# Two levels of Strassen's algorithm instead of one in the up projection of the second block's feed-forward layer

**Profile.** The page is one execution under the profiler, slowest core; times in us unless marked ns, Lnnn a source line. Parts: engine busy times, 40 slices in busy tenths (PEclk is TensorE's granted clock), DMA queues, the critical chain, the costliest instruction groups (busy, mean ns, idle before and its releaser), DMA issues. The chain is left out here.

```text
span 4018.9 us, 41721 instructions
## 1 busy us (share of the span) xinstructions
PE 3777.2 (94%) x16132; PEld 1727.8 (43%) x16132; DVE 2642.6 (66%) x3525; ACT 906.7 (23%) x1740; POOL 567.5 (14%) x415
## 2 busy tenths in 40 slices
PE   7999986999998999995999999899988999999998
PEld 3444442333333444442333333444476444444443
DVE  6878857888885787866788888355543343334676
ACT  2254321111112224421211111242342100000000
POOL 1000002121211000002112111000120022222541
PEclk8999997999999999997999999999999999999999
DMA  8210447999996601065899998311011111111454
GB/s 309 77 42 1 147 153 293 346 355 351 350 346 204 228 0 43 0 231 204 316 354 349 355 346 304 94 36 32 12 45 52 55 42 42 42 42 44 181 199 167
DMA packets 186966, 682.51 MB, mean 170 GB/s; under 512 B 16657, under 2 KB 80785, under 8 KB 137617
## 3 DMA queue, kind: packets, MB, share of 16 engines
q1 hardware_dynamic: 177264, 646.27, 43.0%
q0 software_dynamic: 9504, 33.56, 3.4%
HBM read 637.83 MB, written 41.94 MB: 169 GB/s over the span
## 5 line engine op out<-in xcount | busy, mean ns | idle before, releaser
L1751 PE MATMUL ps<-w_raw,h_act 128*64 128x512 f32 x2048 | 455.2, 597 | 6.2 <-ACT h_act L1865 6.2
L1804 PE MATMUL ps<-w_down,h_act 128*128 128x512 f32 x960 | 417.2, 592 | 0.6 <-DVE h_act L1986 0.6
L1751 PE MATMUL ps<-w_t,h_act 128*64 128x512 f32 x1536 | 342.0, 594 | 0.0
L3479 PE MATMUL ps<-h_act,arena_two 128*128 128x512 f32 x704 | 313.2, 592 | 1.8 <-ACT h_act L462 1.0
L1000 DVE SCALAR_TENSOR_TENSOR y<-y,par_one 128x1024 f32<-128x1024 f32 x240 | 307.4, 1281 | 3.1
L1751 PEld LDWEIGHTS ps<-w_raw,h_act 128*64 128x64 f32 x2048 | 148.7, 138 | 299.6 <-issue 299.6
L1804 PEld LDWEIGHTS ps<-w_down,h_act 128*128 128x128 f32 x960 | 180.1, 190 | 217.6 <-issue 215.2
L1727 POOL DMA_INDIRECT x_rows<-h_act,idx x30 | 161.0, 5367 | 569.6 <-DVE h_act L2031 569.6
L3479 PE MATMUL ps<-arena_two 128*128 128x512 f32 x528 | 237.3, 592 | 0.0
L2321 PE MATMUL ps<-h_act,arena_two 128*128 128x512 f32 x544 | 235.1, 592 | 1.1 <-DVE h_act L473 1.0
L660 PE MATMUL ps<-h_act,arena_a 128*128 128x512 f32 x512 | 223.3, 596 | 9.8 <-ACT h_act L462 5.0
(11 more groups left out here) (490 smaller groups left out, 5826.4 us busy)
## 6 DMA issues: line engine op xcount, KB each, us to landing
w_raw<-in_w_gate SPq DMA_DIRECT2D x128, 1024.0 KB, 7.0
w_raw<-in_w_up SPq DMA_DIRECT2D x128, 1024.0 KB, 9.5
w_down<-in_w_down SPq DMA_DIRECT2D x128, 1024.0 KB, 8.2
arena_two<-in_ffn_w_down SPq DMA_DIRECT2D x44, 1024.0 KB, 4.8
arena_two<-in_ffn_w_up SPq DMA_DIRECT2D x22, 1024.0 KB, 5.0
arena_b<-in_w_ada SPq DMA_DIRECT2D x32, 512.0 KB, 5.2
arena_two<-in_w_in SPq DMA_DIRECT2D x21, 512.0 KB, 4.0
arena_two<-x_rows SPq DMA_DIRECT2D x20, 512.0 KB, 7.0
```

Of the source, the lines that this page charges most:

```text
L1751: last = nc.tensor.matmul(out[w * TOK:(w + 1) * TOK, :], left[:, k, :], right[:, w, k, :], start=begins and k == 0, stop=k == KH1 - 1, ski ...
L1804: last = nc.tensor.matmul(ps[:, 4 + i, :], hidT[:, k * P:(k + 1) * P], down[:, c, k % 2, i * HALF:(i + 1) * HALF], start=(k == 0), stop=(k ...
L3479: last = nc.tensor.matmul(ps[:, q % 8, :], left[:, k, :], right[k], start=k == 0, stop=k == KH - 1)
```

**Timings so far.**

| | us |
|---|---|
| time, median of 3 executions (lowest to highest) | 4015.94 (4011.93 to 4019.88) |
| span of the profiled execution | 4018.9 |
| TensorE (PE) busy in it | 3777.2 (94%) |
| DVE busy | 2642.6 (66%) |
| up stage and what precedes it from 3150.00 to 3224.00: PE busy | 69.23 of 74.00 |
| 3224.00 to 3739.27, up stage: PE, DVE, POOL, ACT busy | 515.24, 213.85, 127.42, 39.17 of 515.27 |
| 3739 to the end, down stage: PE, DVE, POOL busy | 266.24, 183.58, 104.25 of 280 |

**Task.**

```python
def conv_glu_ffn(h, w_up, conv_w, conv_b, w_down):
    gate, val = jnp.split(h @ w_up, 2, axis=-1)
    gate = causal_dwconv(gate, conv_w, conv_b)      # 3 taps along the tokens
    return (jax.nn.silu(gate) * val) @ w_down

# ... in second_block, then the last norm:
h = rms_norm_2(x, norm_ffn[l]) * (1.0 + sc2) + sh2
x = x + gt2 * conv_glu_ffn(h, ffn_w_up[l], ffn_conv_w[l], ffn_conv_b[l], ffn_w_down[l])
return rms_norm_2(x, norm_final)
```

**Patch.** The up projection goes by two levels: the seven products of a set (now 11 sets, each with two gate tiles and two value tiles) are each split again into seven, so a set has 49 small products of 2 matmuls with 256 moving columns (1078 matmuls). PE adds the outer products that share a result straight into PSUM: the eight banks become two regions of four banks (`in_z`, `in_x`), each holding the seven inner results of 256 columns, and a corner is copied out by ACT before PE adds the next product to it. The inner weight sums go to POOL, the outer weight sums from POOL to DVE, the forms of `h` at both levels are made by DVE at the start, and DVE also unfolds seven inner results into four blocks. Since these forms take the room of `hid`, the hidden tiles of all sets but the last are written to DRAM (`hid_rows`) and read back as the up stage ends. The down stage is unchanged but for names, places, its first two chunks (the order of their products) and the moment at which DVE makes their weight sums.

```diff
+INNER = (1, 2, 6, 5, 7, 3, 4)
+SLOT_OF = {1: 0, 6: 1, 7: 2, 2: 3, 3: 4, 4: 5, 5: 6}
+OPENS_BANK = (1, 2, 5, 3)
+N_IN = 7 * 2 * P
+N_FORMS, E_RING = 7, 5
+F_M1, F_M2, F_M6, F_M5, F_M7, F_M3, F_M4 = range(N_FORMS)
...
+    n_sets, final = KF // 2, KF // 2 - 1
...
+    def region(i):
+        return flat(ps[:, 4 * (i % 2):4 * (i % 2) + 4, :])[:, 0:N_IN].rearrange("p (s n) -> p s n", s=7)
+    def in_z(n):
+        return region(n + 1)
+    def in_x(n):
+        return region(n)
+    def quad(n, row, half):
+        return ff.slots[n % 2][:, half * 4:(half + 1) * 4, row * 2 * P:(row + 1) * 2 * P]
+    def left_blocks(n, kind):
+        return {F_M1: quad(n, 0, 0), F_M2: quad(n, 0, 1), F_M6: ff.s2, F_M5: ff.s1, F_M7: quad(n, 1, 0), F_M3: ff.s4, F_M4: quad(n, 1, 1)}[kind]
...
+                def spill(n):
+                    sp.wait_ge(hid_made, 4 * n + 4)
+                    for i in range(2):
+                        sp.dma_start(hid_rows[2 * n + i], ff.hid_new[i]).then_inc(spilled, 16)
+                def reload(c):
+                    sp.wait_ge(spilled, 32 * (c + 1))
+                    for i in range(2):
+                        sp.dma_start(hid[2 * c + i], hid_rows[2 * c + i]).then_inc(reloaded[c], 16)
...
+                for n in range(n_sets - 2):
+                    sp.wait_ge(m4_done, n + 1)
+                    up(n + 2)
+                    spill(n)
+                sp.wait_ge(m2_done, final + 1)
+                reload(0)
                 down(0)
-                sp.wait_ge(tapped, CONV_FF * KF)
...
+                def inner_sums(n, kind):
...
+                    nc.gpsimd.tensor_tensor(s1, a21, a22, ALU.add).then_inc(l_made, 1)
+                    pool.wait_ge(l_made, made + 1)
+                    nc.gpsimd.tensor_tensor(s2, s1, a11, ALU.subtract).then_inc(l_made, 1)
+                    nc.gpsimd.tensor_tensor(a21, a11, a21, ALU.subtract).then_inc(l_made, 1)
+                    pool.wait_ge(l_made, made + 3)
+                    nc.gpsimd.tensor_tensor(s4, a12, s2, ALU.subtract).then_inc(l_made, 1)
                 for n in range(n_sets):
-                    sums(n)
+                    pool.wait_ge(s_made, 4 * n + 4)
+                    for kind in range(N_FORMS):
+                        inner_sums(n, kind)
...
+                def outer_product(n, kind, out, begins):
+                    a11, a12, a21, a22 = quarters(left_blocks(n, kind))
+                    s1, s2, s4 = ff.ring[(N_FORMS * n + kind) % E_RING]
+                    f = ff.forms[kind]
+                    operands = {1: (a11, f["f11"]), 2: (a12, f["f21"]), 6: (s2, f["t2"]), 5: (s1, f["t1"]), 7: (a21, f["t3"]),
+                                3: (s4, f["f22"]), 4: (a22, f["t4"])}
+                    pe.wait_ge(l_made, 4 * (N_FORMS * n + kind + 1))
...
+                    for j in inner:
+                        left, right = operands[j]
+                        if n == 0 and kind == F_M6 and j == 7:
+                            pe.wait_ge(f_made, 12)
+                        opens = begins and j in OPENS_BANK
+                        for k in range(2):
+                            last = nc.tensor.matmul(out[:, SLOT_OF[j], :], left[:, k, :], right[:, k, :], start=opens and k == 0, stop=k == 1,
+                                                    skip_group_check=not opens)
+                    last.then_inc(form_done[kind], 1)
...
+                m2(0)
                 for n in range(n_sets):
-                    if n >= 2:
+                    if n:
                         m1(n)
-                    if n:
                         m2(n)
-                    m6(n)
-                    m7(n)
-                    m5(n)
-                    m3(n)
-                    m4(n)
-                done = (m1_done, m2_done, m6_done, m7_done, m5_done, m3_done, m4_done)
+                    pe.wait_ge(m1_kept, n + 1)
+                    outer_product(n, F_M6, in_z(n), False)
+                    pe.wait_ge(c11_made, n + 1)
+                    outer_product(n, F_M5, in_x(n), True)
+                    pe.wait_ge(u2_kept, n + 1)
+                    outer_product(n, F_M7, in_z(n), False)
+                    pe.wait_ge(m5_kept, n + 1)
+                    outer_product(n, F_M3, in_x(n), False)
+                    pe.wait_ge(c22_made, n + 1)
+                    outer_product(n, F_M4, in_z(n), False)
+                done = (d1_done, d2_done, d6_done, d7_done, d5_done, d3_done, d4_done)
+                pe.wait_ge(c12_made, n_sets)
+                    if r == 0:
+                        steps = [(c, kind) for kinds in ((M1, M2, M6, M7), (M5, M3, M4)) for c in range(2) for kind in kinds] + steps[14:]
...
+                def outer_sums(n):
+                    a11, a12, a21, a22 = quad(n, 0, 0), quad(n, 0, 1), quad(n, 1, 0), quad(n, 1, 1)
+                    dve.wait_ge(up_landed[n % 2], 64 * (n // 2 + 1))
+                    if n:
+                        dve.wait_ge(m5_done, n)
+                    nc.vector.tensor_tensor(ff.s1, a21, a22, ALU.add).then_inc(s_made, 1)
+                    dve.wait_ge(s_made, 4 * n + 1)
+                    nc.vector.tensor_tensor(ff.s2, ff.s1, a11, ALU.subtract).then_inc(s_made, 1)
+                    dve.wait_ge(s_made, 4 * n + 2)
+                    nc.vector.tensor_tensor(a21, a11, a21, ALU.subtract).then_inc(s_made, 1)
+                    if n:
+                        dve.wait_ge(m3_done, n)
+                    nc.vector.tensor_tensor(ff.s4, a12, ff.s2, ALU.subtract).then_inc(s_made, 1)
...
+                def corner_11(n):
+                    dve.wait_ge(m1_kept, n + 1)
+                    dve.wait_ge(m2_done, n + 1)
+                    nc.vector.tensor_tensor(ff.snap_ab[:, 0], ff.snap_ab[:, 0], in_x(n), ALU.add).then_inc(c11_made, 1)
+                def corner_22(n):
+                    dve.wait_ge(m5_kept, n + 1)
+                    dve.wait_ge(m7_done, n + 1)
+                    nc.vector.tensor_tensor(ff.snap_c, ff.snap_c, in_z(n), ALU.add).then_inc(c22_made, 1)
+                def corner_12(n):
+                    dve.wait_ge(u2_kept, n + 1)
+                    dve.wait_ge(m3_done, n + 1)
+                    nc.vector.tensor_tensor(ff.snap_ab[:, 1], ff.snap_ab[:, 1], in_x(n), ALU.add).then_inc(c12_made, 1)
...
+                def gate_blocks(n):
+                    dve.wait_ge(c11_made, n + 1)
+                    dve.wait_ge(c12_made, n + 1)
+                    s = [ff.snap_ab[:, :, i, :] for i in range(7)]
+                    g0, g1 = (x[:, edge:].rearrange("p (o q n) -> p o q n", o=2, q=2) for x in g)
+                    plus(g0[:, :, 0, :], s[0], s[3])
+                    after(plus(s[0], s[0], s[1]))
+                    after(plus(s[2], s[0], s[2]))
+                    after(plus(s[1], s[0], s[6]))
+                    after(plus(g0[:, :, 1, :], s[1], s[4]))
+                    plus(g1, ff.snap_ab[:, :, 5:7, :], s[2].unsqueeze(2).to_broadcast([P, 2, 2, 2 * P])).then_inc(gates_made, 1)
+                    dve.wait_ge(gates_made, n + 1)
+                def value_blocks(n, of, to):
+                    after(plus(to[:, 3, :], to[:, 0, :], of[:, 3, :]))
+                    after(plus(to[:, 0, :], to[:, 0, :], of[:, 1, :]))
+                    after(plus(to[:, 2, :], to[:, 0, :], of[:, 2, :]))
+                    after(plus(to[:, 1, :], to[:, 0, :], of[:, 6, :]))
+                    after(plus(to[:, 4, :], to[:, 1, :], of[:, 4, :]))
+                    return plus(to[:, 5:7, :], of[:, 5:7, :], to[:, 2, :].unsqueeze(1).to_broadcast([P, 2, 2 * P]))
+                def first_values(n):
+                    dve.wait_ge(m4_done, n + 1)
+                    kept = ff.snap_ab[:, 1]
+                    after(nc.vector.tensor_copy(kept[:, 0, :], in_z(n)[:, 0, :]))
+                    value_blocks(n, in_z(n), kept).then_inc(val_made, 1)
+                    dve.wait_ge(val_made, n + 1)
+                def second_values(n):
+                    after(value_blocks(n, ff.snap_c, ff.snap_c))
...
+                        inner_forms(F_M1, 0)
+                        inner_forms(F_M2, 4)
...
+                for n in range(n_sets):
+                    if n < final:
+                        outer_sums(n + 1)
+                    corner_22(n)
+                    corner_12(n)
+                    if n == final:
+                        weight_sums(0)
+                    gate_blocks(n)
+                    if n == final:
+                        dve.wait_ge(m5_done, n_sets)
+                        weight_sums(1)
+                    first_values(n)
+                    conv(n, 0)
+                    conv(n, 1)
+                    second_values(n)
+                    if n < final:
+                        corner_11(n + 1)
+                    weigh(n)
```

More of the change, by code:

```diff
@@ L2136, in __init__ @@
         self.step, self.junk = [arrays[:, 17 * S:18 * S], core.gates2[:, 1 - DEPTH % 2, :]], self.vv[:, 2, :]
[L2138 to L2159, removed]
@@ L2160, in __init__, with at, shaped, thirds @@
```

(138 more changed lines are left out.)

408 lines of the change are left out of this document (186 added, 222 removed).

**Outcome.** Run time went up by 1.6%.

| | before | after |
|---|---|---|
| time, median of the runs compared (lowest to highest), us | 4015.01 (4011.93 to 4019.88) | 4076.97 (4075.26 to 4081.16) |
| ratio, 95% interval | | 1.0155 [1.014, 1.0169] |
| span of the profiled execution, us | 4018.9 | 4076.2 |
| up stage in it: first product to first down product, us | 534.5 | 572.8 |
| down stage: first down product to the end, us | 279.8 | 305.6 |

The forecast was 4006 us in a range of 3985 to 4036. In the traces the up stage is 38.3 us longer, the down stage 25.8 us longer, and the up stage began 6.9 us earlier.

What follows compares the result with a forecast made beforehand. PE was taken to bound the up stage. Minus 61 (shorter PE work), plus 34 (stops at s4), plus 5 (start), plus 12 (end) gave -10 us: 4006 us, range 3985 to 4036; faster 0.5, same 0.24, slower 0.26.

Steps and rivals of the forecast that it cites:

- PE's saving: Up stage: 2156 records at 0.217 us (468 us) replace 1232 (529 us), weight loads staying hidden: minus 61 us.
- 5 us are lost at the start: At the start DVE makes more forms of the activations before M5 and M7 may run: plus 5 us.
- The stop at s4: Steady sets: s4 waits for M3, the corner sum follows, then M4 begins: about 3.4 us, ten sets, plus 34.
- The step that failed: Steady sets: DVE's other work, some 32 us, should fit in 46 us; 2 us of slack before M5.
- The start of the down stage: DVE has about 16 us left before preparing the third down chunk, PE only two chunks meanwhile: plus 12 us.
- The way of the hidden tiles through DRAM: Hidden tiles written to DRAM and read back: overlaps with other work and costs nothing more.
- The way to the slow side that was named: Up stage: 256-column records keep 0.26 us, PE needs 561 us for 529, time near 4099 us; slower overall 0.26.

**Why the prediction was wrong.**

The change made the kernel slower, 4076.97 us for 4015.01, because a chain of VectorE (DVE) work, stretched by GpSimd working beside it, and no longer TensorE (PE) alone, sets the pace of the up stage after it. The stage is 11 sets of two gate and two value tiles. PE goes through the seven outer products of a set in the order M1, M2, M6, M5, M7, M3, M4; before M5 and M4 it waits for a corner sum that DVE takes out of PSUM, and ahead of M4's corner DVE makes s4, a weight sum of the next set, which itself waits for M3. From the end of a set's product M3 to the start of the next set's M5, PE has four products to do, 112 records (the profile's rows, two for each matmul) of 0.216 us or 24.2 us, while DVE's chain between these points takes 32.8 us. With PE's 18.4 us from M5 to M3's end that makes 51.2 us for a set (52.7 to 54.2 in four of ten), where its 196 records of PE need 42.3. With s4 moved behind the corner sum and GpSimd's weight sums thinned to 8 of 128 columns (the rest left out), the stops in the steady sets went and the kernel took 3986.98 us, less than before the change.

- *PE's saving.* The forecast was that 2156 records at 0.217 us replace 1232 at 0.429 us, 61 us less, and 5 us are lost at the start: right. With DVE's two delays taken away the up stage took 479.1 us for 534.5 before, 55.4 us less: PE was busy 60.1 us less and idle 4.7 us more.
- *The stop at s4.* The forecast was ten stops of 3.4 us, 34 us, since the sum s4 stands ahead of the corner sum that M4 waits for: the mechanism and length were right (ten stops of 3.25 us, 32.5 in all). What was not seen is that PE mostly returns from such a stop at a granted clock of 0.50. With GpSimd's sums thinned and only these stops left, the up stage took 527.0 us, and 479.1 us without them: 47.9 us, 15 more than their length. In the kernel after itself this half clock cost nothing, since PE had to wait for DVE again before M5.
- *The step that failed.* "The rest of DVE's work, some 32 us per set, should fit in the 46 us of a set, though the corner before M5 has only 2 us of slack." The sum was right for a DVE by itself (30.8 us a set with GpSimd's sums thinned) and came to 38 us in the kernel after, still under 46. It failed at the slack before M5, because DVE's operations were priced as they run with GpSimd mostly idle: the durations came from rows of the kernel before, in whose up stage GpSimd was busy for 127 of 515 us, or in which DVE read PSUM. GpSimd's 28 sums start once s4 is made and run for 28 us, over just this part of DVE's chain. Then the convolution's operations take 1634 and 1264 ns for 1289 and 751, sums of 512 and 256 elements 1125 and 857 ns for 691 and 424: 6 x 0.434 + 5 x 0.433 + 4 x 0.345 + 2 x 0.513 + 0.40 (one sum of 1024) = 7.6 us a set. Part of that DVE would otherwise have spent waiting for M4 to end (1.0 us), so the corner before M5 was ready 29.5 us after M4's start for 23.2 with thin sums: 2.7 us of slack there, a second stop of 3.4 us in each set here. With GpSimd's sums on 8 of 128 columns the kernel took 4032.33 us, 44.6 less, and this stop was gone.
- *The two delays are not to be added.* With s4 moved alone the kernel took 4068.87 us, 8 less, which isn't clear of noise; with GpSimd thinned alone 44.6 less; with both 90 less (3986.98 us). While DVE's chain is longer than PE's, a stop taken out of it comes back as another: with s4 moved alone, a 1.75 us stop before M2 and 3.76 for 3.44 us before M5, and the half clock fell on the stretch from M5 to M3's end, which took 21.2 us for 18.4.
- *The start of the down stage.* Forecast 12 us more, measured 25.8. The backlog of DVE was seen, and so was its stop (10.1 us). Two more were not: the second chunk's weight sums come 2.9 us late, and the weights of the fourth chunk are ordered behind the last hidden tile and 2.5 MB of other loads (3.2 us). The kernel before loads the same 2.5 MB ahead of these weights but waits for no hidden tile there, and PE didn't stop for a load in its first round of chunks. A lower clock came on top (0.61 to 0.92 in the stretches of 10 us from 3770 to 3820 us). With DVE's work of the last set cut to 8 columns or left out the down stage took 293.8 us, with those loads moved ahead as well 286.9, against 279.8 before.
- *The way of the hidden tiles through DRAM.* "Overlaps and costs nothing more" held in the steady sets, where no wait of PE ended on a load. At the start of the down stage the order of the loads around it cost about 7 us: with DVE's last set cut so, 293.8 us fell to 286.9 when the fourth and fifth chunk's weights were ordered ahead of the last hidden tile and the 2.5 MB. Which of these two holds them was not run apart.
- *The way to the slow side that was named* was the wrong one: 256-column records at 0.26 us. They ran at 0.216 us.

In sum, by the stages of the traces: -61 + 5 as forecast; GpSimd's slowing of DVE 46, for which the forecast had nothing (the up stage fell from 572.8 to 527.0 us without it); s4 and its clock 48 for 34; the down stage 26 for 12. That is +64; the spans differ by 57, as the stage began 6.9 us earlier. The split between the two delays hangs on the order in which they are taken away: with s4 moved first it is 8 and 86 (572.8, 565.2, 479.1 us).

The Trainium skill's page "SBUF — State Buffer", section "Who interferes with whom", says that a VectorE instruction with two SBUF inputs contends with a GpSimd instruction that reads SBUF, and one with at most one SBUF input doesn't unless it is in a two-port mode. This case agrees for sums of 256 elements: 857 ns beside GpSimd's full sums and 424 beside thin ones with both inputs in SBUF, 421 in both kernels with one input in PSUM. The convolution's first operation, with one tensor input from SBUF, slowed too (1264 for 751 ns); whether it runs in such a mode no run here shows. The forecast didn't use the page.

**What to carry to other kernels.**

When a change moves work to engines beside the bottleneck, compare the chain between two of PE's waits with PE's work between them, not the sums of a period: 38 us of DVE in a set of 51 us looked like room, and 32.8 against 24.2 us decided. Take the durations of that chain from rows in which GpSimd works on SBUF at the same time, or lay its sums where DVE reads PSUM or waits (not tried here). And price a stop of PE with what follows it: with GpSimd's sums thinned, 3.25 us of waiting cost 4.8 us on average, because most stops were followed by half clock and nothing else held PE up; where PE soon waits again, as behind M4 in the kernel after, the slow stretch costs nothing.

**What the runs showed of the hardware.**

DVE and GpSimd slow each other, but don't simply take turns. In the kernel after (start, us, line), DVE makes sums in SBUF until 3364.3 us and reads PSUM until 3367.8:

```profile
3357.30 7.02 DVE L3806 TENSOR_TENSOR arena_two<-arena_two 128x512 f32<-128x512 f32 x6 [0.46 <-DVE arena_two L3803]
...
3364.82 2.24 DVE L3806 TENSOR_TENSOR arena_two<-arena_two,ps 128x256 f32<-128x256 f32 x5
```

GpSimd's sums of 256 elements meanwhile:

```profile
3361.05 1.06 POOL L3512 TENSOR_TENSOR h_act<-h_act,gate_row 128x256 f32<-128x256 f32 x1
3362.07 1.17 POOL L3513 TENSOR_TENSOR gate_row<-gate_row 128x256 f32<-128x256 f32 x1
...
3365.67 0.73 POOL L3512 TENSOR_TENSOR h_act<-h_act,c_row 128x256 f32<-128x256 f32 x1
...
3369.68 1.70 POOL L3513 TENSOR_TENSOR arena_two<-arena_two 128x256 f32<-128x256 f32 x1
```

They take 0.73 us when DVE reads PSUM, 1.05 to 1.17 us against DVE's sums of 512 elements, which then take about 1.1 us each, and up to 1.70 us beside its convolution. One pair of a DVE and a GpSimd sum takes about 1.15 us, less than 0.69 + 0.73 = 1.42 us, the sum of what they take alone. The same page of the Trainium skill calls the shared port pair an exclusive lock (section "Who interferes with whom"), under which the second instruction waits for the whole of the first (section "Summary: rules for kernel authors"). By these rows part of the two instructions overlaps; spans of GpSimd are rough, and the rows don't show which part.

A record of 256 fp32 columns with a 128x128 weight tile of its own holds 0.216 us, half of 0.429 for 512: weight loads stay hidden at that width.

PE's clock after a stop was not decided by the length of the stop alone. With thin GpSimd sums nine of the ten stops of 3.25 us were followed by a stretch at a granted clock of 0.50, which cost 1.7 us each (44.27 for 42.59 us from M4's start to the end of M3 in the next set). With s4 moved alone all ten stops of 3.76 to 3.79 us before M5 were, and none of the ten of about 1.75 us before M2. But in the kernel after, seven stops of 3.43 to 3.46 us before M5 were followed by full clock, while eight of ten stops of 3.25 us before M4 were not. What made the difference stays open.
